# Two weight sums of a seven-product tile: by an accumulating DMA instead of by VectorE

**Profile.** The page is one execution under the profiler, slowest core; times in us unless marked ns, Lnnn a source line. Parts: engine busy times, 40 slices in busy tenths (PEclk is TensorE's granted clock), DMA queues, the critical chain, the costliest instruction groups (busy, mean ns, idle before and its releaser), DMA issues.

```text
span 860.8 us, 12383 instructions; the slowest of 8 cores (857.5 to 860.8 us)
## 1 busy us (share of the span) xinstructions
PE 835.9 (97%) x4924; PEld 786.5 (91%) x4924; DVE 668.5 (78%) x969; ACT 398.4 (46%) x493; POOL 39.1 (5%) x36
## 2 busy tenths in 40 slices
PE   3999999999999999999999999999999999899996
PEld 3999999999999999999999989988997788888886
DVE  3989977756677677774876967867999986989886
ACT  4634333414324324421343343463234688698765
POOL 0000000000000000000001521100000003100000
PEclk9999999999999999999999999999999999999999
DMA  8320221411221321231123225466232566899993
GB/s 239 104 99 1 98 98 51 147 49 49 99 97 51 108 89 50 88 110 49 49 99 147 98 74 197 159 210 224 99 147 99 160 232 222 285 347 344 341 324 140
DMA packets 21257, 122.06 MB, mean 142 GB/s; under 512 B 2496, under 2 KB 2768, under 8 KB 9424
## 3 DMA queue, kind: packets, MB, share of 16 engines
q1 hardware_dynamic: 20448, 119.29, 40.3%
q10 hardware_dynamic: 576, 1.44, 0.5%
q0 software_dynamic: 176, 0.55, 0.2%
HBM read 120.74 MB, written 0.52 MB: 141 GB/s over the span
## 4 chain that ended last, share of the span: by engine, by line
PE 88%; DVE 5%; ACT 2%; DMA 2%; issue 1%; POOL 1%; SPq 1%; ACTq 0%; DVEq 0%
PE ps L566 11%; PE ps L567 11%; PE ps L568 11%; PE ps L651 9%; PE ps L655 9%; PE ps L654 9%; PE ps L596 8%; PE ps L598 8%; PE ps L600 8%; DVE w_lo L1414 3%; DMA raw<-w_slabs 2%; POOL y L546 1%; ACT w_hi L1109 1%; PE ps L620 1%; PE ps L844 1%
## 5 line engine op out<-in xcount | busy, mean ns | idle before, releaser
L1095 ACT ACTIVATE w_hi<-raw 128x1024 fp32r<-128x1024 f32 (+2 forms) x112 | 101.1, 909 | 161.6 <-PE ps L651 66.3
L1405 DVE TENSOR_TENSOR w_lo<-raw,w_hi 128x1024 fp32r<-128x1024 f32 (+2 forms) x112 | 115.7, 1041 | 46.3 <-ACT w_hi L1095 45.4
L1109 ACT ACTIVATE w_hi<-raw 128x1024 fp32r<-128x1024 f32 x98 | 102.5, 1058 | 87.7 <-PE ps L566 79.6
L1414 DVE TENSOR_TENSOR w_lo<-raw,w_hi 128x1024 fp32r<-128x1024 f32 x98 | 120.7, 1252 | 27.8 <-ACT w_hi L1109 27.5
L598 PE MATMUL ps<-f_lo,w_hi 128*128 128x352 f32 x352 | 113.2, 322 | 0.0
L596 PE MATMUL ps<-f_hi,w_hi 128*128 128x352 f32 x352 | 113.0, 322 | 0.0
L654 PE MATMUL ps<-h_lo,w_hi 128*128 128x352 f32 x288 | 92.9, 322 | 0.0
L655 PE MATMUL ps<-h_hi,w_lo 128*128 128x352 f32 x288 | 92.9, 322 | 0.0
L651 PE MATMUL ps<-h_hi,w_hi 128*128 128x352 f32 x288 | 92.9, 322 | 0.0
L600 PE MATMUL ps<-f_hi,w_lo 128*128 128x352 f32 x352 | 84.9, 323 | 0.0
L566 PE MATMUL ps<-h_hi,w_hi 128*128 128x288 f32 (+2 forms) x224 | 72.5, 324 | 0.0
(11 more groups left out here) (217 smaller groups left out, 1749.5 us busy)
## 6 DMA issues: line engine op xcount, KB each, us to landing
raw<-w_slabs SPq DMA_DIRECT2D x64, 1024.0 KB, 5.4
raw<-w_slabs SPq DMA_DIRECT2D x18, 768.0 KB, 5.2
late_raw<-w_slabs SPq DMA_DIRECT2D x13, 1024.0 KB, 12.7
last_raw<-w_slabs SPq DMA_DIRECT2D x11, 1024.0 KB, 18.3
raw<-w_slabs SPq DMA_DIRECT2D x22, 256.0 KB, 3.6
later_raw<-w_slabs SPq DMA_DIRECT2D x4, 1024.0 KB, 19.6
x_t<-x_in ACTq DMA_DIRECT2D x4, 352.0 KB, 10.4
x_t<-x_in SPq DMA_DIRECT2D x4, 352.0 KB, 13.0
```

The lines of the kernel that those rows point to most:

```text
L1109: a.activation(ring_slab(w_hi, s), raw_slab(s), ACT.Copy).then_inc(slab_rounded, 1)
L1405: v.tensor_tensor(ringed(w_lo, first, n, wide), staged(d, at, n, wide), ringed(w_hi, first, n, wide).bitcast(F32), ALU.subtract).then_inc( ...
L1414: v.tensor_tensor(ring_slab(w_lo, s), raw_slab(s), ring_slab(w_hi, s).bitcast(F32), ALU.subtract).then_inc(slab_split, 1)
```

**Timings so far.**

| | us |
|---|---|
| time, median of 3 runs | 862.78 (862.67 to 862.94) |
| span of the profiled execution, slowest core | 860.8 (cores 857.5 to 860.8) |
| TensorE matmuls busy | 835.9 (97%) |
| VectorE busy | 668.5 (78%) |
| ScalarE busy | 398.4 (46%) |
| GpSimd busy | 39.1 (5%) |

**Computes.**

```python
def swiglu_ffn(h, w_gate, w_up, w_down):
    return (jax.nn.silu(h @ w_gate) * (h @ w_up)) @ w_down

x = x + 0.5 * swiglu_ffn(rmsnorm(x, ffn1_norm), ffn1_w_gate, ffn1_w_up, ffn1_w_down)
h = rmsnorm(x, mix_norm)          # then a convolution branch and an attention branch, gated and added to x
...
x = x + 0.5 * swiglu_ffn(rmsnorm(x, ffn2_norm), ffn2_w_gate, ffn2_w_up, ffn2_w_down)
return rmsnorm(x, final_norm)     # SEQ = D_MODEL = 1024, D_FF = 2816, float32
```

**Patch.** Of the seven granules in `raw`, numbers 1, 4, 5 and 6 are loaded, 2 is the sum of 1 and 6, 3 the sum of 4 and 6, 0 the sum of 3 and 1, and at the end 6 becomes the sum of 0 and 5. Before, one VectorE addition made 2 and 3 (`first_sums`). Now SyncE's queue first loads granule 6's data a second and a third time, into 2 and 3; once all three transfers of the load have landed, a DMA from GpSimd's queue reads the first two granules of the tile from HBM again and adds them to 2 and 3. `second_sum`, and ScalarE's split of 2 and 3, wait for it.

```diff
-    _n = 32 if _w == STAGE else 16
+    _n = 48 if _w == STAGE else 16
     LANDED.append(_n + (LANDED[_d - 2] if _d >= 2 else 0))
+
+SUMS_LANDED = {}
+for _d, (_, _w) in enumerate(LOADS):
+    if _w == STAGE:
+        SUMS_LANDED[_d] = 16 + max([SUMS_LANDED[_e] for _e in SUMS_LANDED if _e % 2 == _d % 2], default=0)
 # SyncE
+                    last = w_slabs[d][:, 3 * GRANULE:4 * GRANULE].unsqueeze(1).broadcast_to([P, 2, GRANULE])
+                    sp.dma_start(staged(d, 2, 2), last).then_inc(load_landed[d % 2], 16)
                     sp.dma_start(flat(staged(d, 1, 1)), w_slabs[d][:, 0:GRANULE]).then_inc(load_landed[d % 2], 16)
                     sp.dma_start(flat(staged(d, 4, 3)), w_slabs[d][:, GRANULE:4 * GRANULE]).then_inc(load_landed[d % 2], 16)
 # GpSimd, ahead of all its other work on this stage
+            for i in range(PLAIN, FT):
+                d = D_TILE[i]
+                pool.wait_ge(load_landed[d % 2], LANDED[d])
+                pool.dma_start(staged(d, 2, 2), w_slabs[d][:, 0:2 * GRANULE].rearrange("p (i c) -> p i c", i=2),
+                               accum_op=ALU.add).then_inc(sum_landed[d % 2], 16)
 # ScalarE, split_to
-                        made = 2 if at < 2 else 1 if at < 4 else 0 if at < 6 else 3
-                        if made:
-                            act.wait_ge(sums_made, 3 * (D_TILE.index(d) - PLAIN) + made)
+                        if 2 <= at < 4:
+                            act.wait_ge(sum_landed[d % 2], SUMS_LANDED[d])
+                        elif at < 2 or at == 6:
+                            act.wait_ge(sums_made, 2 * (D_TILE.index(d) - PLAIN) + (1 if at < 2 else 2))
 # VectorE
-            def first_sums(i):
-                d = D_TILE[i]
-                dve.wait_ge(load_landed[d % 2], LANDED[d])
-                at = STAGE * (d % 2)
-                v.tensor_tensor(staged(d, 2, 2), raw[:, at + 1:at + 5:3, :],
-                                staged(d, 6, 1).broadcast_to([P, 2, GRANULE]), ALU.add).then_inc(sums_made, 1)
             def second_sum(i):
                 d = D_TILE[i]
-                dve.wait_ge(sums_made, 3 * (i - PLAIN) + 1)
+                dve.wait_ge(sum_landed[d % 2], SUMS_LANDED[d])
                 v.tensor_tensor(staged(d, 0, 1), staged(d, 3, 1), staged(d, 1, 1), ALU.add).then_inc(sums_made, 1)
```

More of the change, by code:

```diff
@@ L341, in build_block @@
         load_landed = [sem(f"load_landed{i}") for i in range(2)]
+        sum_landed = [sem(f"sum_landed{i}") for i in range(2)]
         granule_rounded, granule_split, granule_used = sem("granule_rounded"), sem("granule_split"), sem("granule_used")
@@ L1524, in third_sum @@
                 d = D_TILE[i]
-                dve.wait_ge(sums_made, 3 * (i - PLAIN) + 2)
+                dve.wait_ge(sums_made, 2 * (i - PLAIN) + 1)
                 v.tensor_tensor(staged(d, 6, 1), staged(d, 0, 1), staged(d, 5, 1), ALU.add).then_inc(sums_made, 1)
@@ L1571, in _ @@
                                     ALU.subtract).then_inc(t5_made, 1)
-                    if later is not None:
-                        first_sums(later)
                     dve.wait_ge(product_ready, 7 * u + 5)
@@ L1590, in _ @@
                     if c and j == 0:
-                        if following:
-                            first_sums(last + 1)
                         rest_of_hidden1(last, n - 1)
                     if following and j == (0 if c else 3):
-                        if not c:
-                            first_sums(last + 1)
                         second_sum(last + 1)
@@ L1599, in _ @@
                     if following and j == (4 if c else 5):
-                        first_sums(last + 2)
                         second_sum(last + 2)
```

**After the run.** The edit cost 6.3% of the run time.

The changed kernel takes 918.34 us (913.41 to 919.96) against 862.79 us: 1.0635 times as long, 95% interval 1.0605 to 1.0666. The forecast was 865.8 us, in a range that ended at 876.

What follows compares the result with a forecast made beforehand. TensorE, busy throughout the first feed-forward network, was taken to set the pace; VectorE's savings gave nothing, and one TensorE wait of 2 to 4 us was added: 862.8 + 3 = 865.8 us, range 862.3 to 876.

Steps and rivals of the forecast that it cites:

- Taking 18 additions of about 1.22 us off VectorE: First feed-forward network: takes some 22 us off VectorE and nothing directly off the end, as TensorE sets the pace.
- The place named as tight, the first seven-product tile: After the first chunk: a late second sum holds back the residual add, so TensorE waits 2 to 4 us, once.
- The order of events: First seven-product tile: load, accumulating DMA, second sum, residual add, then TensorE's eighth down column, which needs that add's bank.
- the slack: First seven-product tile: 1.5 us, so the second sum may start some 10 us after the load's issue.
- the latency, 12 to 14 us for load and sum: Ahead of the second sum: about 7 us for the 1.5 MB load, 5 to 7 us for GpSimd's accumulating transfer.
- later chunk boundaries should absorb about 14 us: Chunk ends after the first, VectorE less full: about 14 us of latency costs nothing; beyond that each pays too.
- its long upper side: Upper part of the range, up to 876 us, for later chunk boundaries paying if latency exceeds about 14 us.

**Why the prediction was wrong.**

The forecast was a little slower, 865.8 us, and the kernel took 918.34 us against 862.79. The direction held, the size did not.

**The main cause.** The two sums that the DMA makes now arrive 20 to 23 us after the load's issue at a chunk's end, and 15 to 16 us in the middle of a chunk. VectorE runs in order and stands 78.2 us in all before the addition that needs them. Behind it in its order are the residual adds of the down columns and the differences of the products, and TensorE waits 39.9 us in this stage, where it did not wait at all. With the very same DMAs, and the two remaining additions put later in VectorE's order, the kernel took 870.69 us and VectorE stood 9.4 us: 47.6 of the 55.6 us are the place of the waiting, not the traffic.

**What held.** Taking 18 additions of about 1.22 us off VectorE gave nothing: it works 20.8 us less, and TensorE, which sets the pace, gained none of it. The place named as tight, the first seven-product tile, is where TensorE waits longest: 10.1 us, for the residual add held back by the sum. The order of events was as forecast, and so was the slack. There the sum could be used some 10 us after the load's issue before TensorE had to wait. The latency less TensorE's wait came out at 10.2 us in four kernels: 20.3 less 10.1 in the change, 14.2 less 4.0 with the copies loaded but all sums on VectorE, 16.4 less 6.2 with the accumulating DMA but no copies, 15.5 less 5.3 with the next load held back until the sum had landed.

**The step that failed: the latency, 12 to 14 us for load and sum, scaled by bytes from a 1024 KB load and a plain 512 KB transfer.** It was 20.3 us there: 9.7 us for the load with its two copies, where about 7 was estimated, and 10.6 us for the sum, where 5 to 7 was. Already the scaling was off: 5.4 us for 1024 KB gives 8.1 us for 1.5 MB, not 7. And it took each transfer as alone. In the middle of a chunk, with no other load of its core in flight, the sum did take 5.4 to 6.1 us. At a chunk's end the next tile's load is issued some 7 to 8 us after the first, and with the copies that is before the first has landed, so the sum runs beside it. With that load held back until the sum had landed, the sum after the first chunk took 5.8 us in place of 10.6, and the run 904.2 us. The two times agree with what the Trainium skill, page "DMA: Bandwidth & Descriptors", section "Queues, rings and completion order", says of a DMA engine: that it takes turns, packet by packet, between the queues it has work for. No run here shows the turns themselves. Holding the load back moved much of the wait to the next tile's sum, so running beside the load explains the long sum, and not all of the loss; the load took 8.7 to 9.7 us even then.

**The consequence: "later chunk boundaries should absorb about 14 us".** That held. Latency less wait was 14.3 and 14.8 us at the ends of the three-tile chunks, 17.8 and 17.9 us at those of the four-tile ones. With the accumulating DMA but no copies (871.7 us) the latency there was 12 to 13 us, and no down column waited; with the copies but no accumulating DMA (869.7 us) it was 12 us, and none waited either. With 21 to 23 us all four paid, 3.5 to 6.5 us each and 21.1 us in all, on top of the 10.1 us after the first chunk, which alone the forecast had priced, at 2 to 4 us. The fourth tile of a four-tile chunk paid too: its sum came 6 to 7.5 us too late for VectorE and held back the difference that the seventh product waits for (7.7 us in three waits). The forecast named the later boundaries as its long upper side, and the mis-sized latency carried the kernel beyond it.

**What was left out of the sum: TensorE's clock.** After each of the five stops at a chunk's end its matmul records were 0.49 us long in place of 0.32. After the longest, of 10.1 us, the granted clock was 0.75 in the mean of the next ten microseconds, where 0.5 is the 1.2 GHz level and 1.00 the 2.4 GHz one. Of ten windows of 40 us from 100 to 500 us, all at 1.00 before, eight had a mean of 0.87 to 0.97; the two in which TensorE did not stop stayed at 1.00. Its matmuls were busy 853.0 us in place of 835.9: 17.1 us on top of the 39.9 us of waits. A wait on the engine that sets the pace was priced at its length, and cost nearly half as much again.

The slower arrival of a load by its copies was measured (8.8 us for its 768 KB part, 5.2 before); whether that is the bytes, the smaller pieces of 2 KB or the eight cores reading at once was not tried, and stays open.

**What to carry to other kernels.**

Work moved from an engine with time to spare to a DMA is paid in latency: a transfer that waits for another to land is a second round trip, here 5 to 13 us in place of an addition of 1.2 us. Where an engine runs in order, list what stands behind the new wait, and for whom; if the transfer is to stay, put its consumer late in the order, where waiting holds back little (870.7 against 918.3 us here, though 862.8 without the transfer). Take a transfer's time from a moment as busy as the one it will meet, and check slack against the sum of the delays, since two delays that each fit may not fit together, and one can push the other to a busier moment and make it longer.

**What the runs showed of the hardware.**

An accumulating DMA of 512 KB into SBUF took 5.3 to 7.5 us from GpSimd's issue to the consumer's start when no other load of its core ran, 5.3 to 5.8 us at 14 of the 18 places of the kernel that holds the next load back. The one plain 512 KB transfer of that queue took 4.2 us from issue to landing in the kernel before. With the next 1.5 MB load issued 0.9 to 3.4 us ahead of it, the accumulating DMA took 9.6 to 13.4 us. VectorE's additions were as fast with all the added traffic as without (the 128x512 addition of the second sum took 688 ns in the median after, 689 before), so nothing here shows the transfers slowing VectorE's own accesses.
